# The sum for the mean of a LayerNorm: from ScalarE copies of single chunks to GpSimd sums of two chunks

## The diff under test

GpSimd adds two neighbouring f32 chunks into one bf16 buffer (a ring of three), when the second of them is ready. ScalarE makes the square of each chunk and no copy. TensorE makes eight products of squares for each tile and four products of sums, each after the square of the odd chunk.

```diff
--- before.py
+++ after.py
@@ -632,6 +632,7 @@
         s_av, s_sa, s_g, s_y, s_z = sem("av"), sem("sa"), sem("g"), sem("y"), sem("z")
         s_zq, s_st, s_mean, s_m2, s_var, s_lnv, s_rstd = (sem(n) for n in ("zq", "st", "mean", "m2", "var", "lnv", "rstd"))
         s_sub, s_mul, s_affa, s_affp = sem("sub"), sem("mul"), sem("affine_act"), sem("affine_pool")
+        s_zs = sem("pair_summed")
         s_agm, s_ag = sem("bias_scaled"), sem("u_cols")
         s_bd, s_pj, s_pe, s_sk, s_zq0 = sem("bd"), sem("pj"), sem("pj_act"), sem("sink"), sem("bd_zero")
         s_qe, s_rot, s_t1, s_t2, s_rpd, s_rpp = (sem(n) for n in ("q_evicted", "rotated", "cos_part", "sin_part", "roped_dve", "roped_pool"))
@@ -761,7 +762,8 @@
                 load(wi)
             e.dma_start(out=cst[:], in_=consts).then_inc(s_cst, 16)
             e.dma_start(out=swap_sb, in_=swap).then_inc(s_cst, 16)
-            n_mul = n_up = n_affp = n_raw = n_av = n_y = n_pj = n_s = n_pe = n_zero = n_rot = n_rpd = n_rpp = n_pv = 0
+            z_at = {}
+            n_pair = n_mul = n_up = n_affp = n_raw = n_av = n_y = n_pj = n_s = n_pe = n_zero = n_rot = n_rpd = n_rpp = n_pv = 0
             ready = {}
             added = None
             n_bds = 0
@@ -786,6 +788,7 @@
                         used[st[3]] = (s_av, n_av)
                 elif st[0] == "out":
                     n_y += 1
+                    z_at[st[4], st[3]] = n_y
                     if st[8]:
                         for wi in st[7]:
                             used[wi] = (s_y, n_y)
@@ -859,6 +862,14 @@
                 elif st[0] == "release":
                     used[st[2][0]] = (s_t1, n_rot)
                     used[st[2][1]] = (s_t2, n_rot)
+                elif st[0] == "sq" and st[2] % 2:
+                    _, t, c = st
+                    n = TILES[t][1]
+                    w.wait_ge(s_z, z_at[t, c])
+                    if n_pair >= 3:
+                        w.wait_ge(s_st, 2 * (n_pair - 3) + 2)
+                    e.tensor_tensor(out=zb[:, n_pair % 3, 0:n], in0=hts[t][:, c - 1, :], in1=hts[t][:, c, :], op=ALU.add).then_inc(s_zs, 1)
+                    n_pair += 1
                 elif st[0] == "apply":
                     n_mul += 1
                 elif st[0] == "u" and u_engine(st[1], st[2], st[4]) == "pool":
@@ -924,7 +935,6 @@
                     w.wait_ge(s_z, z_at[t, c])
                     if n_stc >= 3:
                         w.wait_ge(s_st, n_stc - 2)
-                    e.activation(out=zb[:, b, 0:n], in_=hts[t][:, c, :], func=AF.Copy)
                     e.activation(out=zq[:, b, 0:n], in_=hts[t][:, c, :], func=AF.Square).then_inc(s_zq, 1)
                     n_stc += 1
                 elif st[0] == "lnA":
@@ -1285,8 +1295,11 @@
                         until_empty(b1, b2)
                     n_zq += 1
                     w.wait_ge(s_zq, n_zq)
-                    e.matmul(banks[b1][:, 0:n], lhsT=onesd, rhs=zb[:, (n_zq - 1) % 3, 0:n], start=(c == 0), stop=(c == KC - 1))
-                    e.matmul(banks[b2][:, 0:n], lhsT=onesd, rhs=zq[:, (n_zq - 1) % 3, 0:n], start=(c == 0), stop=(c == KC - 1)).then_inc(s_st, 1)
+                    m = e.matmul(banks[b2][:, 0:n], lhsT=onesd, rhs=zq[:, (n_zq - 1) % 3, 0:n], start=(c == 0), stop=(c == KC - 1))
+                    if c % 2:
+                        w.wait_ge(s_zs, n_zq // 2)
+                        m = e.matmul(banks[b1][:, 0:n], lhsT=onesd, rhs=zb[:, (n_zq // 2 - 1) % 3, 0:n], start=(c == 1), stop=(c == KC - 1))
+                    m.then_inc(s_st, 1)
                     if c == KC - 1:
                         n_ln += 1
                         emptied[b1] = [(s_m2, n_ln), (s_mean, n_ln)]
```

## What the kernel has to compute

```python
def layer_norm(x, g, b):
    xf = x.astype(jnp.float32)
    mu = jnp.mean(xf, axis=-1, keepdims=True)
    var = jnp.mean(jnp.square(xf - mu), axis=-1, keepdims=True)
    return ((xf - mu) * lax.rsqrt(var + LN_EPS)).astype(x.dtype) * g + b

def ffn_sublayer(h, shift, scale, gate, w_in, w_out, g, b):
    y = swiglu(modulate(h, shift, scale), w_in, w_out)
    return layer_norm(ALPHA * h + FFN_RES * gate * y, g, b)
...
        h_lat = layer_norm(ALPHA * h_lat + m_lat[5] * y_lat, ln_g[i, 1], ln_b[i, 1])
```

## The kernel as it stood

| what | before |
|---|---|
| device time, two runs | 3318.79 and 3725.58 us (median 3522.18) |
| device time of the profiled execution | 3322.84 us |
| span of the profiled execution, slowest core | 3321.0 us |
| TensorE busy (matmul) | 3102.7 us, 93% |
| VectorE busy | 1540.4 us, 46% |
| ScalarE busy | 1316.8 us, 40% |
| GpSimd busy | 625.2 us, 19% |
| granted TensorE clock, eight cores | 0.989 to 0.993 |

### One profiled run, no edit

One profiled execution on the slowest core, in us unless ns is written; L12 is line 12 of the kernel. 1 busy time (PEld: TensorE's weight loads), 2 busy tenths in 40 slices (PEclk: granted clock), 3 DMA queues, 4 the chain that ended last, 5 costly groups with the idle time before them and its releaser, 6 DMA issues.

```text
span 3321.0 us, 62422 instructions; the slowest of 8 cores (3301.1 to 3321.0 us)
## 1 busy us (share of the span) xinstructions
PE 3102.7 (93%) x22472; PEld 1743.0 (52%) x22472; DVE 1540.4 (46%) x2770; ACT 1316.8 (40%) x2617; POOL 625.2 (19%) x1300
## 2 busy tenths in 40 slices
PE   4999999889999899999999999999788889999997
PEld 2455555577776644555554555555466664444443
DVE  1323225577777772232255222227577787322126
ACT  1210114466666563201144300134478886420127
POOL 1000001443222241000012000003553323200000
PEclk9999999999999999999999999999899999999998
DMA  9330530322322113305302423320111101431202
GB/s 197 71 63 8 95 55 13 53 45 43 57 49 44 34 26 53 69 4 101 62 13 39 77 36 64 64 48 15 22 20 20 20 13 30 77 54 31 47 10 102
DMA packets 107628, 161.09 MB, mean 49 GB/s; under 512 B 64448, under 2 KB 64704, under 8 KB 106688
## 3 DMA queue, kind: packets, MB, share of 16 engines
q0 software_dynamic: 42144, 126.50, 22.0%
q1 hardware_dynamic: 65184, 30.59, 3.5%
HBM read 262.55 MB, written 8.39 MB: 82 GB/s over the span
## 4 chain that ended last, share of the span: by engine, by line
PE 83%; issue 5%; ACT 4%; DVE 4%; DMA 2%; SPq 1%; POOL 1%; ACTq 0%; DVEq 0%; POOLq 0%
PE psum L1218 39%; PE psum L1266 20%; PE psum L1274 4%; PE psum L1304 3%; ACT work L998 3%; PE psum L1401 2%; PE psum L1447 2%; PE psum L1311 2%; PE psum L1330 2%; DVE nm L1150 1%; PE psum L1288 1%; PE psum L1289 1%; PE psum L1380 1%; SPq L741 1%; PE psum L1371 1%
## 5 line engine op out<-in xcount | busy, mean ns | idle before, releaser
L1218 PE MATMUL psum<-uT,ring 128*128 128x512 bf16 (+1 forms) x6688 | 1355.5, 364 | 26.0 <-DVE uT L1072 11.3
L1218 PEld LDWEIGHTS psum<-uT,ring 128*128 128x128 bf16 x6688 | 652.6, 98 | 703.7 <-issue 44.6
L915 ACT ACTIVATE arena<-psum 128x512 f32<-128x512 f32 (+1 forms) x418 | 235.4, 563 | 1370.0 <-PE psum L1218 1369.9
L1078 DVE TENSOR_TENSOR arena<-psum,arena 128x512 bf16<-128x512 f32 (+1 forms) x418 | 271.5, 650 | 1055.4 <-ACT arena L915 1055.1
L1266 PE MATMUL psum<-arena,ring 128*128 128x512 bf16 (+1 forms) x3344 | 689.4, 362 | 0.3
L1150 DVE TENSOR_REDUCE nm<-psum 128x1 f32<-128x641 f32 (+3 forms) x544 | 421.9, 776 | 180.7 <-PE psum L1376 108.6
L1266 PEld LDWEIGHTS psum<-arena,ring 128*128 128x128 bf16 x3344 | 326.5, 98 | 336.0 <-issue 1.0
L998 ACT ACTIVATE work<-psum,nm 128x641 bf16<-128x641 f32 (+3 forms) x544 | 412.2, 758 | 162.0 <-DVE nm L1150 154.5
L1095 DVE SCALAR_TENSOR_TENSOR hT<-psum,raw,hT 128x512 f32<-128x512 f32 (+1 forms) x376 | 267.4, 711 | 422.1 <-PE psum L1266 383.3
L871 POOL TENSOR_SCALAR uT<-hT,Acol,raw 128x512 bf16<-128x512 f32 (+1 forms) x192 | 180.9, 952 | 438.8 <-DVE hT L1119 438.8
L1401 PE MATMUL psum<-cst,work 128*128 128x128 bf16 x2528 | 228.9, 218 | 0.6 <-ACT work L998 0.4
(11 more groups left out here) (103 smaller groups left out, 2852.4 us busy)
## 6 DMA issues: line engine op xcount, KB each, us to landing
ring<-ffn_w_in POOLq DMA_DIRECT2D x88, 512.0 KB, 7.2
ring<-w_mod POOLq DMA_DIRECT2D x72, 512.0 KB, 6.3
ring<-ffn_w_out POOLq DMA_DIRECT2D x40, 512.0 KB, 6.7
hT<-xT SPq DMA_DIRECT2D x4, 2048.0 KB, 15.6
outT<-hT SPq DMA_DIRECT2D x16, 512.0 KB, 2.7
ring<-na_w_qk POOLq DMA_DIRECT2D x8, 512.0 KB, 5.7
arena<-ring SPq DMA_DIRECT2D x256, 16.0 KB, 1.8
work<-ring SPq DMA_DIRECT2D x256, 16.0 KB, 1.8
```

The costliest lines, as they stand in the source:

```text
L915: e.activation(out=sa[:, n_av % 2, 0:n], in_=banks[n_av % 2][:, 0:n], func=AF.Silu).then_inc(s_sa, 1)
L1078: e.tensor_tensor(out=gT[:, jl, off:off + n], in0=banks[2 + n_av % 2][:, 0:n], in1=sa[:, n_av % 2, 0:n], op=ALU.mult).then_inc(s_g, 1)
L1218: m = e.matmul(banks[bank][:, 0:w], lhsT=of(kc), rhs=uT[:, kc, off:off + w], start=(kc == 0), stop=(kc == KC - 1))
```

## On the chip

Change in run time: +0.66%.

The changed kernel is slower by 0.7%: the ratio of its times to those of the kernel before is 1.0066, with a 95% interval from 1.0037 to 1.0095. The executions compared took 3327 to 3355 us, those of the kernel before 3317 to 3324 us; executions over 1.5% above the fastest of their kernel, in which a die ran at a lower clock for long, are left out for either. The profiled execution took 3342.12 us against 3322.84 us.

The account below looks back on a forecast made before the run. TensorE was taken to set the pace in the tails. Gains of 22.5 + 1 less 4 us gave about 19, less 1 or 2 for waits 18 us; forecast 3303 us against 3318.8, range 3294 to 3321 us.

Parts of the forecast that it names:

- The removed products: Sublayer tails: one statistics product fewer per pair of chunks takes 22.5 us off TensorE, nearly all of it on the path.
- The sum's duration: GpSimd, tails: each of 112 added additions was priced by the nearest form, two f32 operands to bf16, 1.27 us.
- VectorE's speed beside GpSimd: Mixer tails: VectorE was taken to work 0.75 + 1.28 us a chunk plus 0.68 us a tile, 16.9 us a tile.
- the other side: GpSimd and VectorE slow each other reading f32, inputs come late; nine mixer tiles and six boundaries lose 2 us each: 3330 us.
- the 4 us set aside for VectorE: Mixer tails: VectorE becomes the limit, so about 0.5 us of each of nine tiles' 0.86 us gain is lost.
- The sum should be there in time: Mixer tails: GpSimd busy 3.8 of about 4 us a pair; the consumer comes two slots after the sum, so no lateness.
- 1 or 2 us: Stage boundaries: new waits there take 1 or 2 us more off the gain of about 19 us.

## Looking back

### Why the prediction was wrong

**The removed products: right.** The prediction said that the kernel loses 112 of 224 products for the mean, 22.5 us of TensorE, of which 18 us would reach the end. (18 us off the 3318.8 us it started from is 3300.8 us and not the 3303 us that it forecast; the gap is small against what follows.) With four products a tile and no sum on GpSimd, the even chunks left out of the mean, the kernel took 3299.6 and 3301.5 us, about 20 us less than the kernel before beside it (3318 to 3325 us), and TensorE was busy 20.4 us less.

**The sum's duration: right, and not the point.** It took the GpSimd addition at 1.27 us, from the nearest form. The median was 1.267 us; the mean, 1.364 us, has in it the sums that began while VectorE worked on two operands in SBUF and took 1.69 us.

**VectorE's speed beside GpSimd: this step failed.** The prediction went on with 0.75 us for the addition of the output and 1.28 us for a pair of subtracts or multiplies, as they were before, and left a slowdown of the two engines to the other side. It also said that VectorE would be the limit of the attention tails at 16.9 us a tile. Neither held. VectorE's 0.75 and 1.28 us overlap a little: in the kernel before, a multiply starts 0.67 us after the addition of 0.75 us (1207.44 and 1206.77 us). By an estimate from these numbers a tile takes VectorE 8 x (0.67 + 1.28) + 0.68 = 16.3 us, and without the sum a tile did take 16.4 us, TensorE's own time, so the 4 us set aside for VectorE were not lost. With the sum, the two multiplies that ran beside a sum took 2.35 us for 1.28 us, and VectorE, then without a gap at 5.02 us for a pair of chunks, became the limit: TensorE waited for the sums of chunks that were not yet there. The later tiles took 18.1 and 20.1 us, against 17.3 us before. The attention tails together went from 147.8 to 155.1 us where they should have fallen to 140.4.

The main cause of the outcome is this: the sums on GpSimd cost more than the 22.5 us that the removed products gave. Against the same kernel without the sums they cost 14.7 us in the attention tails, 15.2 us between the tails and 3.1 us in the FFN tails. In the attention tails GpSimd's addition of two f32 chunks in SBUF holds up VectorE's f32 subtracts and multiplies that start while it runs, where VectorE has under 0.3 us to spare for each chunk (it idled 0.19 to 0.21 us before an addition in the kernel before). With a scaling of one chunk by a multiplier and an addend for each partition in its place, which was itself stretched to 1.79 us beside them, the multiplies kept 1.28 us, the kernel took 3307 to 3313 us, and 8.2 of the 14.7 us were gone; the other 6.5 us stayed, in tiles in which TensorE still waited for the late result (0.92 us in one place). One operand is not enough to be harmless: a copy of one chunk with constants as scalars, 0.61 us long, still made the pair of multiplies 1.70 us. Which of the sum's traits stops VectorE, its two operands, its instruction or its length, is not shown. With the sums taken out of the two attention tails alone, and the even chunks left out of the mean there, the kernel took 3311 to 3316 us and was 0.24% faster than before.

The Trainium skill states a rule for this in "SBUF — State Buffer", section "Who interferes with whom": a VectorE instruction with two inputs in SBUF contends with a GpSimd instruction that reads SBUF, and one with at most one such input, outside the 2-port performance modes, does not. The trace agrees: VectorE's addition of the output, whose other input is in PSUM, took 0.74 or 0.75 us before and after, and the multiplies, with both inputs in SBUF, 1.28 and 2.35 us. The same section says that the shared ports are an exclusive lock that goes to whoever issues first. For the sum the trace agrees: started ahead of the multiplies it kept 1.26 us and they lost 1.07 us, and started behind one it took 1.69 us. The scaling with a multiplier and an addend for each partition differs: it started 0.04 us ahead of the multiplies and was itself the one that was stretched, to 1.79 us. The measurement decides.

**"The sum should be there in time": failed too.** The prediction counted GpSimd's busy time in the middle of a tail (3.8 of about 4 us for a pair of chunks) and two slots between the sum and its product. It took that slack to be enough. TensorE waited 32.4 us for sums in all. At the end of an FFN tail the last sum stood in GpSimd's queue behind the next inputs and the issues of four weight loads, and the wait was 7.4 us. With that sum made ahead of the loads the wait was 5.2 us, and the time fell to 3323 us. The "1 or 2 us" that the prediction took off for waits at stage boundaries were mis-sized: the stretches between the tails grew by 15.8 us, and are 15.2 us longer than with no sum. The order in GpSimd's queue accounts for 4.5 us of this; what the rest is made of is left open.

**The way to the other side was named, and its size came out in part by luck.** The prediction priced the slowdown of the two engines at each of the nine attention tiles and six boundaries at 2 us, for 3330 us, and left that outside its range. Executions at full clock took 3327 to 3331 us, 0.3% more than before. The mechanism was right for VectorE in the attention tails, at 14.7 us for nine tiles. At the boundaries the named reason, inputs that come late because the engines slow each other, is not what the runs show first: TensorE waited for sums that stood in GpSimd's queue, its waits for next inputs from VectorE stayed as they were (11.3 us before, 11.4 us after), and with the sums taken out of the attention tails the stretches between kept 14.5 of their 15.2 us.

The rest of the measured 0.7% is the lower clock of a group of cores, which seven of ten executions had. Core 3 at a granted clock of 0.80 from 610 to 770 us ended 24 us behind core 5 at 1.00. The low stretch began there 6 us after TensorE's 7.40 us wait at the start of the first attention, and no such group appeared in nine executions of the kernel in which that wait was 2.2 us shorter. But the kernel with sums in the FFN tails alone had the same 7.4 us wait, and in six of its seven executions up to 3366 us no such group; the seventh, 3365.3 us, had four cores at 0.97 to 0.98. What sets the lower clock off is left open.

### What to carry to other kernels

Before work is moved to GpSimd, look at what VectorE does at that moment. An addition of two SBUF operands on GpSimd can have to be paid for with VectorE's time as well, here 1.07 us for one of 1.26 us, where an instruction of VectorE with both inputs in SBUF starts behind it. A busy share of 19% for GpSimd and 46% for VectorE says nothing about a tail in which VectorE idles 0.2 us a chunk. And a result that TensorE consumes in order should not be made by an engine whose queue holds load issues and the next stage's inputs ahead of it.

### What the runs showed of the hardware that was not expected

- A pair of VectorE's f32 128x512 multiplies took 1.28 us alone, 2.35 us beside a GpSimd tensor_tensor of 1.26 us that started first, 1.70 us beside a GpSimd tensor_scalar with constants of 0.61 us, and 1.28 us beside a GpSimd tensor_scalar with a multiplier and an addend for each partition, which then took 1.79 us itself.
- GpSimd copies 512 f32 columns to bf16 in 0.61 us with constants as scalars; with scalars for each partition the median was 0.77 us.
- A GpSimd tensor_tensor that started while VectorE worked on two SBUF operands took 1.69 us instead of 1.26 us, and VectorE's instruction mostly kept its 0.68 us.
- Two cores of a die (2 and 3) ran at a granted clock of about 0.8 for 160 us while the other six had 0.98 to 1.00. It cost about 20 us of the time. Four executions of the changed kernel ended within 2 us of 3343 us, each with two or four cores at a mean clock of 0.98.
